# Memory attention with w_mq folded into the keys and w_mo into the values

## The chip, the cores and the metric

The program runs on the eight cores of one Trainium2 chip. Each core works on one batch element by itself, so the cores share memory bandwidth and nothing else. The metric is the time in microseconds (us) that the slowest core takes for one execution.

## The reference, cut to what matters

Per batch element, x is 2048 tokens of 1024 values and mem is 256 tokens of 1024. One layer is computed: token mixing (forgetting attention and chunked attention side by side, then an output projection), attention to the memory, and a squared-ReLU MLP. Each part has an RMSNorm before it and one behind it, and is added to the residual. The part that the change touches:

```python
h = rmsnorm(x, g_mem_pre)
mem_n = rmsnorm(mem, g_mem_kv)
q = (h @ w_mq).reshape(B, S, 4, 256)          # four heads of 256
k = (mem_n @ w_mk).reshape(B, M, 4, 256)
v = (mem_n @ w_mv).reshape(B, M, 4, 256)
logits = einsum('bshd,bmhd->bhsm', q, k) / 16
p = softmax(logits)
y = einsum('bhsm,bmhd->bshd', p, v).reshape(B, S, 1024) @ w_mo
x = x + rmsnorm(y, g_mem_post)
```

A head has 256 dimensions and the memory has 256 tokens, so the product of `w_mq` and the keys of the four heads is a 1024 x 1024 matrix, and so is the product of the values and `w_mo`. Neither depends on the query.

## The kernel before

The 2048 tokens are four blocks of 512 (I or J = 0 to 3). Activations are kept transposed in bfloat16 (`actT`, 8 tiles of 128 x 512). A matmul takes a 128 x 128 stationary tile and streams up to 512 columns into one of eight PSUM banks. The weights come in slabs of 1024 x 512: float32 in DRAM, bfloat16 in the four buffers `wsl`, cast by the transfer. All slabs are loaded by the POOL queue in one fixed order; a slab's load waits until the last matmul on its buffer's former slab is done, and every load behind it waits too. The small slabs of the chunked attention's queries (`wcq`) are in the same queue. Inputs, outputs and the rows of the gains (`gbc`) go over the SP queue, also in a fixed order.

The order of the work is written out ahead of time. `schedule()` makes one list of units; every engine goes through it in that order, with semaphores between the engines. In stage J the attention of block J is cut into slots (`sb`: probabilities times values of the slot before; `sa`: scores, then an exponential on ScalarE and masks on VectorE), and the dense work is cut into beats with a weight. `merge` lays the slots evenly over the weights. In stage 0 the dense work is the projections of block 1 and the keys of the memory (`kk`). In stage J from 1 on it is the f2 part of the MLP of block J-2, then `front_beats(J-1)` and the f1 part of block J-1. The stage `last` has no attention; the pieces of f2 of block 2 are laid between the beats of block 3.

`front_beats` holds, for block I: the first site (`op` with site mix: the output projection; `ob`: residual; `xa`, `xb`, `tr`: the norm of the next part, normalised on ScalarE and VectorE, transposed on TensorE, multiplied by the gain on VectorE, L1074), and then memory attention:

- `kk` (stage 0) and `vv` (block 0, as fill in the border beats of the first site): keys and values of the memory, into `kmT` and `vm`.
- `q`: eight units of eight matmuls; evacuated with the factor 1/16 by VectorE (L1095).
- `ms`: the scores of a head, two banks of two matmuls of `kmT` with `qT`; the exponential on ScalarE (L965).
- `mn`: the sums of the exponentials by two matmuls with ones, then Ln and Exp on ScalarE for the reciprocal.
- `mp`: probabilities times values, two banks of two matmuls; VectorE multiplies by the reciprocal (L1226) while it evacuates.
- `op` with site mem: the projection by `w_mo`, eight units of eight matmuls, then the site like the first.

All matmuls but those on `sb`, f2 and the transposes stand in the helper line L646; f2 is L836, `sb` L751, the transposes L656 and L763.

## Time and profile before

| | |
|---|---|
| median of three runs | 1169.14 us |
| the three runs | 1166.35, 1169.14, 1278.17 us |
| profiled execution | 1164.88 us |
| its span on the slowest core | 1163.3 us |
| span of the other cores | 1150.7 to 1162.5 us |
| TensorE busy | 1025.8 us (88%) |
| VectorE busy | 558.1 us (48%) |
| ScalarE busy | 585.0 us (50%) |
| granted TensorE clock, mean of that core | 0.964 |
| bytes moved by its DMA queues | 152.85 MB |

Two of the three runs and the profiled execution lie within 0.4%. The profile is of the slowest core. Busy time of an engine is the union of its instructions; those of TensorE overlap, so their mean durations are longer than the spacing in which they are issued. The granted clock is a share of 2.4 GHz.

### The profile page before, as it was taken

Reading aid. Unit: us, or ns where it says so; the run is one execution under the profiler, and the core shown is the slowest. Engines: PE = TensorE matmul, PEld = TensorE weight load, DVE = VectorE, ACT = ScalarE, POOL = GpSimd, SP = SyncE. Lnnn points to the kernel's source line nnn. Section 1 sums busy time; section 2 is a strip of 40 time slices with the busy share of each in tenths; the row PEclk is TensorE's granted clock in tenths of the full one; section 3 lists DMA queues with packets and bytes.
Section 4 is the critical chain, followed back from the end, with each engine's and each line's share of the span. In section 5 each row is a group of like instructions: output and inputs, shape, how many; then the busy total and the mean of one; then the engine's idle time right before and its main releaser. Section 6 shows DMA issues by size and latency. Waiting matters only on the chain.

```text
span 1163.3 us, 23369 instructions; the slowest of 8 cores (1150.7 to 1163.3 us)
## 1 busy us (share of the span) xinstructions
PE 1025.8 (88%) x7677; PEld 600.2 (52%) x7776; DVE 558.1 (48%) x1229; ACT 585.0 (50%) x1425; POOL 93.3 (8%) x126
## 2 busy tenths in 40 slices
PE   2997879968999996896799999789799989989996
PEld 1543534434455783443444688344344656654585
DVE  2455555476652214736675210563666454374303
ACT  2445465666762454565665365467666342444211
POOL 1000101000000000000010001000000101010000
PEclk9998998989999999999799999999989999999998
DMA  9945969664786679793579667987288799979941
GB/s 210 196 59 93 179 102 158 97 100 92 112 135 116 118 120 206 160 144 46 109 128 145 119 119 116 203 156 118 26 181 134 134 164 182 144 103 194 174 92 73
DMA packets 96180, 152.85 MB, mean 131 GB/s; under 512 B 3264, under 2 KB 82368, under 8 KB 91840
## 3 DMA queue, kind: packets, MB, share of 16 engines
q0 software_dynamic: 86560, 117.46, 66.7%
q1 hardware_dynamic: 9072, 33.56, 8.8%
q8 instruction: 67, 1.10, 0.4%
q10 hardware_dynamic: 432, 0.32, 0.1%
q14 instruction: 49, 0.40, 0.1%
HBM read 260.40 MB, written 8.39 MB: 231 GB/s over the span
## 4 chain that ended last, share of the span: by engine, by line
PE 67%; ACT 12%; issue 8%; DVE 7%; DMA 4%; ACTq 1%; DVEq 0%; SPq 0%; POOL 0%; POOLq 0%
PE bank L646 46%; PE bank L836 17%; ACT pt L925 3%; PE bank L751 3%; DMA wsl<-w_in 2%; ACT arena L873 2%; DMA gbc<-g_mix_post 2%; ACT junk L945 2%; PE bank L656 1%; ACT pt L873 1%; ACTq L444 1%; DVE actT L1074 1%; DVE fkT L1216 1%; DVE xres L1216 1%; DVE arena L1063 1%
## 5 line engine op out<-in xcount | busy, mean ns | idle before, releaser
L646 PE MATMUL bank<-actT,wsl 128*128 128x512 bf16 x1514 | 355.1, 384 | 21.0 <-DMA wsl<-w_in 7.0
L646 PEld LDWEIGHTS bank<-actT,wsl 128*128 128x128 bf16 x1568 | 148.4, 99 | 200.9 <-issue 42.8
L925 ACT ACTIVATE pt<-bank,biasI 128x512 bf16<-128x512 f32 (+3 forms) x288 | 158.8, 635 | 101.3 <-PE bank L646 100.8
L646 PE MATMUL bank<-wsl,actT 128*128 128x512 bf16 x677 | 170.1, 401 | 28.5 <-DVE arena L1202 14.7
L836 PE MATMUL bank<-wsl,arena 128*128 128x256 bf16 x1664 | 190.9, 274 | 2.3 <-ACT pt L925 1.9
L836 PEld LDWEIGHTS bank<-wsl,arena 128*128 128x128 bf16 x1664 | 160.8, 98 | 33.8 <-issue 13.8
L978 ACT ACTIVATE f32p<-bank 128x512 f32<-128x512 f32 x128 | 76.3, 599 | 106.2 <-PE bank L646 103.8
L646 PEld LDWEIGHTS bank<-wsl,actT 128*128 128x128 bf16 x704 | 68.9, 102 | 115.7 <-issue 50.3
L1232 DVE TENSOR_TENSOR arena<-f32p 128x512 bf16<-128x512 f32 x128 | 87.8, 690 | 77.3 <-ACT f32p L978 76.3
L925 ACT ACTIVATE pt<-bank,small 128x128 bf16<-128x128 f32 (+3 forms) x192 | 85.4, 531 | 7.9 <-PE bank L646 6.7
L1290 POOL DMA_DIRECT2D wsl<-w_ff x54 | 38.7, 718 | 464.5 <-PE bank L646 373.7
L656 PE MATMUL bank<-cbf,arena 128*128 128x128 bf16 x336 | 28.8, 235 | 48.4 <-DVE arena L1063 37.7
L989 ACT ACTIVATE junk<-bank 128x256 bf16<-128x256 f32 x64 | 24.1, 385 | 81.7 <-PE bank L836 81.6
L1156 DVE TENSOR_TENSOR pt<-pt,cbf 128x128 bf16<-128x128 bf16 x192 | 37.6, 221 | 55.1 <-ACT pt L925 53.1
L1202 DVE TENSOR_TENSOR arena<-bank,gbc 128x512 f32<-128x512 f32 x48 | 32.9, 689 | 61.0 <-ACT junk L945 44.9
L1074 DVE TENSOR_TENSOR actT<-bank,small 128x1024 bf16<-128x1024 bf16 x48 | 58.5, 1218 | 3.8 <-PE bank L656 3.6
L945 ACT ACTIVATE junk<-bank 128x512 bf16<-128x512 f32 x64 | 38.2, 598 | 33.7 <-PE bank L646 33.7
L656 PEld LDWEIGHTS bank<-cbf,arena 128*128 128x128 bf16 x336 | 22.4, 105 | 62.0 <-issue 60.3
L1249 DVE TENSOR_TENSOR actT<-bank,gbc 128x512 f32<-128x512 f32 x16 | 11.1, 692 | 81.6 <-ACT junk L989 81.6
L646 PE MATMUL bank<-qz,fkT 64*128 64x512 bf16 (+3 forms) x320 | 46.5, 351 | 3.7 <-DVE actT L1249 1.1
L751 PEld LDWEIGHTS bank<-fv,pt 128*128 128x128 bf16 x1008 | 41.0, 98 | 12.6 <-issue 2.2
L1095 DVE TENSOR_SCALAR actT<-bank 128x512 bf16<-128x512 f32 x32 | 22.1, 692 | 48.9 <-PE bank L646 48.8
(151 smaller groups left out, 1107.1 us busy)
## 6 DMA issues: line engine op xcount, KB each, us to landing
wsl<-w_ff POOLq DMA_DIRECT2D x54, 1024.0 KB, 9.4
wsl<-w_in POOLq DMA_DIRECT2D x17, 1024.0 KB, 12.1
arena<-x SPq DMA_DIRECT2D x16, 512.0 KB, 8.6
wsl<-w_mq POOLq DMA_DIRECT2D x8, 1024.0 KB, 16.2
wsl<-w_mo POOLq DMA_DIRECT2D x8, 1024.0 KB, 15.4
xres<-x SPq DMA_DIRECT2D x12, 512.0 KB, 13.8
wsl<-w_out POOLq DMA_DIRECT2D x6, 1024.0 KB, 9.1
out<-xres SPq DMA_DIRECT2D x12, 512.0 KB, 8.5
```

Source lines behind the costliest of these rows:

```text
L646: inst = eng.matmul(out, lhsT=l, rhs=r, start=(first and i == 0), stop=(last and i == len(pairs) - 1))
L656: inst = eng.transpose(b[:, c, :], xn[:, c * 128:(c + 1) * 128], ident_bf)
L751: inst = eng.matmul(O[:, t * VW:t * VW + 65], lhsT=pt_of(u)[:, t * 128:(t + 1) * 128], rhs=vt[:, 2 * m + e, 0:65], start=(j == first and t ...
L836: inst = eng.matmul(b[:, c0:c0 + 256], lhsT=arena[:, kg * 16 + i, t * 128:(t + 1) * 128], rhs=wt[:, i, :], start=(opens and i == 0), stop= ...
L873: chain(eng.activation(out=xnp(site, I, t), in_=src, func=AF.Square, accum_out=c))
L925: eng.activation(out=pt_of(u)[:, n0:n1], in_=bank_of(u)[:, n0:n1], func=AF.Exp, bias=bias, scale=1.0).then_inc(s["ac_ex"], 1)
L945: eng.activation(out=junk[:], in_=bank_of(u)[:, :], func=AF.Square, accum_out=post_col(site, t, h)).then_inc(s["ac_ps"], 1)
L978: eng.activation(out=rl[:], in_=bank_of(u)[:, :], func=AF.Relu).then_inc(s["ac_rl"], 1)
L1074: eng.tensor_tensor(out=dst[:, :, t * 128:(t + 1) * 128], in0=b, in1=gb, op=ALU.mult).then_inc(s["dv_tr"], 1)
L1156: inst = eng.tensor_tensor(out=P[:, c0:c0 + w], in0=P[:, c0:c0 + w], in1=mk, op=ALU.mult)
L1232: eng.tensor_tensor(out=arena[:, f, :], in0=rl[:], in1=rl[:], op=ALU.mult).then_inc(s["dv_f1"], 1)
L1290: eng.dma_start(out=slab_buf(key), in_=slab_src(key)).then_inc(slab_sem(key)[0], 16)
```

## The change

- `w_mq` comes transposed from the host (`w_mqT`). `kw` multiplies it with the keys of a head: 16 units of four matmuls of 256 columns, evacuated with the gain of the norm before memory attention. `vk` computes the values transposed like the keys (8 units of eight matmuls of 256 columns, in stage 0), and `vw` multiplies them with `w_mo`: 16 units of two matmuls of 512 columns. `vv` goes.
- The evacuated tiles of `kw` and `vw` go in eight groups of four through a ring of three staging areas (`stage`: arena 0 to 7 and a part of `fkT`). SP stores each group to DRAM in bfloat16 (`store_folded`), in front of its loads of the gain row for memory attention. A group from the fourth on is evacuated only when the group three before it is stored.
- `q` multiplies the normalised input with the folded keys, and ScalarE takes the exponential straight from that bank, with the scale 1/16. `ms` and the evacuation of `q` go. In block 0 the exponentials wait for the stores of the groups 6 and 7, whose place they take.
- `mn` gets the product of probabilities and reciprocal on VectorE, from SBUF to SBUF. `mp` goes; `op` with site mem takes the normalised probabilities and the folded values.
- The loads of `q` and `mo` slabs read the folded matrices, in bfloat16 and contiguous in a partition. In block 0 they wait for the stores that they read.
- The gain of the memory norm is in the folded keys, so VectorE's evacuation of the transposes ahead of memory attention is a plain copy.
- `kmT` and `vm` have no memory of their own any more; a fifth slab buffer takes it (NW is 5).

```diff
-NW = 4
+NW = 5
...
-        beats += [(0.5, [("kk", dc)]) for dc in range(8)]
+        beats += [(0.5, [(name, dc)]) for name in ("kk", "vk") for dc in range(8)]
         return beats
     if I == 0:
-        fill = {"ck": [], "cv": [("vv", mt, h) for h in range(2) for mt in range(2)]}
-    beats += [(1.0, ([("fo", I - 1, 2 + c)] if c < 2 and I else []) + [u]) for c, u in enumerate(fill["ck"])]
+        vw = [("vw", h, hm) for h in range(2) for hm in range(8)]
+        beats += [(0.4, [("kw", hp, kq * 4 + k)]) for kq in range(2) for hp in range(2) for k in range(4)]
+        fill = {"ck": vw[:8], "cv": vw[8:]}
...
-    beats += [(1.0, [("q", I, dc)]) for dc in range(4)] + [(0.5, [("ms", I, 0)])]
...
+    for hm in range(8):
+        beats.append((1.0, [("q", I, hm)] + ([("mn", I, hm // 2 - 1)] if hm in (2, 4, 6) else [])))
+    beats.append((0.6, [("mn", I, 3)]))
     return beats + site_beats(I, "mem", "ff", [])
...
+        def kw(u):
...
+            for e in range(2):
+                dcs = [4 * hp + 2 * e + c for c in range(2)]
+                inst = mm(b[:, e * 256:(e + 1) * 256].rearrange("p (a b) -> p a b", b=64),
+                          [(wt[:, dc, (k % 4) * 128:(k % 4) * 128 + 128], kmT(dc)) for dc in dcs])
...
+        def vw(u):
...
+            mm(b[:, :], [(vmT(2 * hd + c)[:, mt * 128:(mt + 1) * 128], wt[:, 2 * hd + c, :]) for c in range(2)]).then_inc(s["pe_pj"], 1)
...
+        def q(u):
+            _, I, hm = u
+            if I == 0:
+                act.wait_ge(*spilled(6 + hm // 4))
+            act.wait_ge(s["pe_ms"], n["pe_ms", u[1:]])
+            eng.activation(out=mem_pt(I, hm // 2, hm % 2), in_=bank_of(u)[:, :], func=AF.Exp, scale=1.0 / 16).then_inc(s["ac_me"], 1)
...
+    def spilled(group):
+        return d[f"fold{group % 3}"], 16 * (group // 3 + 1)
+
+    def stage_free(eng, u):
+
+        group = T["stages"][u] // 4
+        if group >= 3:
+            eng.wait_ge(*spilled(group - 3))
+        elif group < 2:
+            last = (0, "chk", 3) + attn_items(0, "chk")[-1]
+            eng.wait_ge(s["pe_pv"], n["pe_pv", last])
...
+            if site == "mem":
+                eng.tensor_copy(out=dst[:, :, t * 128:(t + 1) * 128], in_=b).then_inc(s["dv_tr"], 1)
...
+        def mn(u):
             _, I, hd = u
-            mrd = mem_rd(("mn", I, hd))
+            mrd = mem_rd(u)
             dve.wait_ge(s["ac_mr"], n["ac_mr", u[1:]])
-            for c in range(2):
-                dve.wait_ge(s["pe_mv"], n["pe_mv", u[1:] + (c,)])
-                eng.tensor_tensor(out=oT[I][:, 2 * hd + c, :], in0=bank_of(u + (c,))[:, :], in1=mrd, op=ALU.mult).then_inc(s["dv_mo"], 1)
+            inst = None
+            for mt in range(2):
+                inst = eng.tensor_tensor(out=oT[I][:, 2 * hd + mt, :], in0=mem_pt(I, hd, mt), in1=mrd, op=ALU.mult)
+            inst.then_inc(s["dv_mo"], 1)
...
+            if key[0] in ("q", "mo"):
+                for group in ((key[2], key[2] + 2) if key[0] == "q" else (4 + 2 * key[2], 5 + 2 * key[2])):
+                    pool.wait_ge(*spilled(group))
...
+        def store_folded():
+            for group in range(8):
+                us = [u for u in T["stages"] if T["stages"][u] // 4 == group]
+                for u in us:
+                    sp.wait_ge(s[T["ev"][u]], n[T["ev"][u], u])
...
+                eng.dma_start(out=dst[:, k0 * 512:(k0 + 4) * 512].rearrange("p (k n) -> p k n", n=512), in_=src).then_inc(spilled(group)[0], 16)
```

## Rows read from the trace of the kernel before

**Rows 1.** The page: busy time, share, instructions; granted clock in tenths, in 40 slices.

```profile
PE 1025.8 (88%) x7677; PEld 600.2 (52%) x7776; DVE 558.1 (48%) x1229; ACT 585.0 (50%) x1425; POOL 93.3 (8%) x126
...
PEclk9998998989999999999799999999989999999998
```

**Rows 2.** The page: shares of the chain that ended last, by engine.

```profile
PE 67%; ACT 12%; issue 8%; DVE 7%; DMA 4%; ACTq 1%; DVEq 0%; SPq 0%; POOL 0%; POOLq 0%
PE bank L646 46%; PE bank L836 17%; ACT pt L925 3%; PE bank L751 3%; DMA wsl<-w_in 2%; ACT arena L873 2%; DMA gbc<-g_mix_post 2%; ACT junk L945 2%; PE bank L656 1%; ACT pt L873 1%; ACTq L444 1%; DVE actT L1074 1%; DVE fkT L1216 1%; DVE xres L1216 1%; DVE arena L1063 1%
```

**Rows 3.** The chain in order of time: start us, length us, what.

```profile
372.47 3.60 PE bank L836 x32
...
1041.17 10.74 PE bank L646 x49
```

**Rows 4.** Groups by form: count | busy us, mean ns | idle before us, releaser.

```profile
L646 PE MATMUL bank<-actT,kmT 128*128 128x512 bf16 x62 | 16.2, 379 | 0.2 <-issue 0.2
...
L646 PE MATMUL bank<-arena,vm 128*128 128x512 bf16 x48 | 12.8, 377 | 0.0
...
L1095 DVE TENSOR_SCALAR actT<-bank 128x512 bf16<-128x512 f32 x32 | 22.1, 692 | 48.9 <-PE bank L646 48.8
...
L1182 DVE TENSOR_SCALAR yn<-y,stat 128x512 bf16<-128x512 f32 x32 | 15.1, 513 | 25.9 <-ACT stat L939 25.8
...
L1232 DVE TENSOR_TENSOR arena<-f32p 128x512 bf16<-128x512 f32 x128 | 87.8, 690 | 77.3 <-ACT f32p L978 76.3
...
L1074 DVE TENSOR_TENSOR actT<-bank,small 128x1024 bf16<-128x1024 bf16 x48 | 58.5, 1218 | 3.8 <-PE bank L656 3.6
...
L965 ACT ACTIVATE arena<-bank 128x512 bf16<-128x512 f32 x24 | 13.0, 596 | 6.9 <-PE bank L646 6.8
```

**Rows 5.** Windows: stretch and length us, busy us per engine, granted clock, DMA share, GB/s.

```profile
134.00:153.00 19.00, 16.56 (x139) 11.08 (x140) 8.70 (x22) 7.18 (x22) 2.88 (x4) 1.00 1.09 174
153.00:200.00 47.00, 40.38 (x255) 18.96 (x257) 26.58 (x48) 27.01 (x66) 4.06 (x5) 0.89 0.80 121
```

**Rows 6.** The timeline of POOL: start us, length us, what, idle before and its releaser.

```profile
133.39 0.87 POOL L1290 DMA_DIRECT2D wsl<-w_out  x1 [13.93 <-PE bank L646]
139.18 0.87 POOL L1290 DMA_DIRECT2D wsl<-w_out  x1 [4.92 <-PE bank L646]
```

**Rows 7.** Transfers: count, KB each, median us to landing; the gain row within 0 to 240 us.

```profile
out<-xres SPq DMA_DIRECT2D x12, 512.0 KB, 8.5
out<-fkT SPq DMA_DIRECT2D x4, 512.0 KB, 2.6
gbc<-g_mix_post SPq DMA_DIRECT2D x1, 512.0 KB, 16.8
wcq<-w_cq POOLq DMA_DIRECT2D x12, 256.0 KB, 7.2
```

**Rows 8.** The timeline of TensorE: behind a gap, and an attention slot.

```profile
90.51 3.57 PE L646 MATMUL bank<-wsl,actT 128*128 128x512 bf16 x8 [4.24 <-DVE cv L1103]
...
195.54 0.65 PE L751 MATMUL bank<-fv,pt 128*128 128x65 bf16 x16
196.12 0.60 PE L646 MATMUL bank<-qz,fkT 64*128 64x512 bf16 x4
```

**Rows 9.** The timeline of ScalarE: the exponentials of an attention slot.

```profile
190.29 2.42 ACT L925 ACTIVATE pt<-bank,biasI 128x512 bf16<-128x512 f32 x4 [3.06 <-PE bank L646]
```

**Rows 10.** The timeline of TensorE: heads of the memory projection, blocks 0 and 2.

```profile
225.97 6.85 PE L646 MATMUL bank<-wsl,actT 128*128 128x512 bf16 x31 [0.60 <-DVE actT L1226]
...
816.18 5.34 PE L646 MATMUL bank<-wsl,actT 128*128 128x512 bf16 x23 [0.24 <-DVE actT L1226]
```

**Rows 11.** Waits on transfers (total us, times, longest), and TensorE's gap at one.

```profile
DVE arena L1202 <- DMA gbc<-g_mix_post: 16.0, 2, 9.4
PE bank L646 <- DMA wsl<-w_in: 7.0, 1, 7.0
...
463.21 7.62 PE L646 MATMUL bank<-wsl,actT 128*128 128x512 bf16 x23 [6.48 <-DVE arena L1202]
```

More of the change, by code:

```diff
@@ L141, in site_beats @@
              [xb[1], ob[2], op(3, 0)], [tr[1], xa[2], op(3, 1)]]
-    border = [[xb[2], ob[3]] + fill[0:1], [tr[2], xa[3]] + fill[1:2], [xb[3]] + fill[2:3], [tr[3]] + fill[3:4]]
-    return [(0.6, b) for b in beats] + [(0.8 if fill else 1.4, b) for b in border]
+    per = len(fill) // 4
+    fill = [fill[per * i:per * i + per] for i in range(4)]
+    border = [[xb[2], ob[3]] + fill[0], [tr[2], xa[3]] + fill[1], [xb[3]] + fill[2], [tr[3]] + fill[3]]
+    return [(0.6, b) for b in beats] + [(0.8 if per else 1.4, b) for b in border]
 def front_beats(I):
@@ L372, in tables @@
             signal("dv_po", u[1:])
-        elif k == "ms":
-            for mt in range(2):
-                signal("pe_ms", u[1:] + (mt,))
-                signal("ac_me", u[1:] + (mt,))
-                sits(u + (mt,), ("ac_me", u[1:] + (mt,)))
+        elif k == "q":
+            signal("pe_ms", u[1:])
+            signal("ac_me", u[1:])
+            sits(u, ("ac_me", u[1:]))
+            slab(("q", u[1], u[2] // 4), ("pe_ms", u[1:]))
         elif k == "mn":
@@ L562, in build, with kmT, vmT, stage @@
     RT = xresf[:, 2048:4096].rearrange("p (h q) -> p h q", h=8)
+    def kmT(dc):
+        return fv[:, 8 + dc // 2, 4 * (dc % 2):4 * (dc % 2) + 4, 0:64]
+    def vmT(dc):
+        return fkT[:, dc // 2, 1024 + dc % 2 * 256:1280 + dc % 2 * 256]
+    def stage(u):
+        i = T["stages"][u] % 12
+        return fkT[:, i - 8, 1536:2048] if i >= 8 else arena[:, i, :]
     hT = [actT[J % 3] for J in range(NSB)]
@@ L888, in evac @@
             if u[0] == "kk":
-                eng.copy(out=kmT[:, u[1], :], in_=b[:, 0:256]).then_inc(s["ac_ev"], 1)
-            elif u[0] == "vv":
-                eng.copy(out=vm[:, u[1], u[2] * 512:(u[2] + 1) * 512], in_=b[:, :]).then_inc(s["ac_ev"], 1)
-            elif u[0] == "q":
-                eng.mul(out=qT[u[1]][:, u[2], :], in_=b[:, :], mul=1.0 / 16).then_inc(s["ac_ev"], 1)
+                eng.copy(out=kmT(u[1]), in_=b[:, 0:256].rearrange("p (h d) -> p h d", d=64)).then_inc(s["ac_ev"], 1)
+            elif u[0] == "vk":
+                eng.copy(out=vmT(u[1]), in_=b[:, 0:256]).then_inc(s["ac_ev"], 1)
+            elif u[0] == "kw":
+                stage_free(act, u)
+                act.wait_ge(d["small"], 16)
+                gain = gcol[:, GC["mem"] + u[2]:GC["mem"] + u[2] + 1]
+                eng.mul(out=stage(u), in_=b[:, :], mul=gain).then_inc(s["ac_ev"], 1)
+            elif u[0] == "vw":
+                stage_free(act, u)
+                eng.copy(out=stage(u), in_=b[:, :]).then_inc(s["ac_ev"], 1)
             else:
@@ L959, in ob @@
             eng.activation(out=post_col(site, t, 4), in_=post_col(site, t, 3), func=AF.Exp, scale=-0.5).then_inc(s["ac_pr"], 1)
[L961 to L965 removed]
+        def q(u):
+            _, I, hm = u
+            if I == 0:
+                act.wait_ge(*spilled(6 + hm // 4))
+            act.wait_ge(s["pe_ms"], n["pe_ms", u[1:]])
+            eng.activation(out=mem_pt(I, hm // 2, hm % 2), in_=bank_of(u)[:, :], func=AF.Exp, scale=1.0 / 16).then_inc(s["ac_me"], 1)
         def mn(u):
```

132 lines of the change are left out of this document (66 added, 66 removed).

## The prediction

> **What bounds the kernel now.** I read the page first. TensorE is busy 88% of the span at a granted clock of eight to ten tenths [rows 1], and the chain that ended last lies on it for 67%, more than half of that in one helper line [rows 2]. Then I took the pace of a dense stretch from the chain in order of time: 49 matmuls of 512 columns take 10.74 us (0.219 us each) and 32 of 256 columns 3.60 us (0.1125 us each) [rows 3]. The means of 379 ns in the grouped rows [rows 4] are the latencies of overlapping instructions, so a removed matmul is priced by the pace and not by its mean. About 140 us of the span are left in which TensorE is idle, and some of the busy time runs at the lower clock: at 90.51 us, after a gap of 4.24 us, eight matmuls take 3.57 us [rows 8], where the dense pace makes 1.75 us. So fewer matmul columns shorten the kernel, if they go from dense stretches, and every new gap costs itself and up to about 1.7 us of lower clock (1.2 instead of 2.4 GHz) behind it.
>
> **Matmuls removed.** Per query block `ms` issues 16 matmuls of 512 columns and `mp` 16: 128 over four blocks (62 of the 64 of `ms` are recorded, and all 48 of `mp` in the first three blocks [rows 4]). `vv` loses 32. Together 160 x 0.219 = 35.0 us.
>
> **Matmuls added.** `vk` 64 of 256 columns, `kw` 64 of 256, `vw` 32 of 512: 128 x 0.1125 + 32 x 0.219 = 21.4 us. Net -13.6 us, with the same number of instructions. By place: +7 us in the first attention stage (`vk`), about 0 in the second (`kw` and `vw` against `vv`, `ms` and `mp` of block 0), and -7 us in each of the blocks 1, 2 and 3. `q`, `mn` and the output projection keep their counts. The rows of `ms` and `mp` show no wait of note around them, so I take their time as wholly on the path.
>
> The Trainium skill ("TensorE: Matmul & The Clock Gate", section on the back-to-back issue gap) gives a sustained pace of about 131 ns for 512 columns and 81 ns for 128. By it 160 x 0.131 would go and at least 32 x 0.131 + 128 x 0.081 come, a saving of at most 6.4 us as an estimate. The trace does not agree: 219 ns [rows 3].
>
> **VectorE and ScalarE.** VectorE loses 32 evacuations of `q` (0.692 us [rows 4]) and 32 of `mp` of the same shape and gets 32 products from SBUF to SBUF, between the 0.513 us of a scaled copy and the 0.690 us of a product of two float32 tiles [rows 4]. That is about 24 us of VectorE less. It is busy 48%, so I count nothing for it. The gain leaves the transposes' evacuation ahead of memory attention (1.218 us, 16 times [rows 4]). A plain copy may take as long, or as little as half; one of each four lies on the path, so 0 to -2.4 us, taken as 0. ScalarE does the same exponentials. The evacuations of `kw` and of the first eight `vw` go to both engines in turn: 12 x 0.596 us on ScalarE [rows 4] beside four attention slots of 2.42 us [rows 9] make 17 us. TensorE has 24 units of 0.44 us, four slots of some 1.25 us (0.65 + 0.60 [rows 8]) and one projection of 1.7 us: also 17.5 us. No engine takes over there, but there is no slack either.
>
> **The staging ring.** Folded pieces wait in three groups of four tiles until SP has stored them. 24 units in 17.5 us are a group in 2.9 us. Group 3 is to be evacuated 8.8 us after the first, store 0 is issued at 2.9 us, so it has 5.9 us to land. Stores of the same 512 KB landed in 8.5 us (12 output tiles), in 2.6 us in the quiet tail, and the slowest transfer of this queue early on took 16.8 us [rows 7]. With 8.5 us the wait is 2.6 us; behind it in their queues are the attention exponentials on ScalarE and the masks on VectorE, and `sb` on TensorE waits for those, so it reaches TensorE and brings the low clock: +4 us. Groups 4 and 5 then find their stores landed. Bounds 0 and +13 us; I take the median row. Stores 6 and 7 also gate the exponentials of `q` 0 and `q` 4 of block 0: between piece 13 and q0's end lie some 7 us of TensorE work, so +1 us.
>
> **The queues.** On SP the eight stores stand ahead of the load of the memory gain row. It is then issued near the first `q` and wanted some 22 us later; transfers of its size took 8.5 to 16.8 us: nothing. On POOL the folded slabs wait for their stores, and the cq and f1 slabs behind them wait too. The third cq slab stands behind the last of them and has about 15 us left, against 7.2 us to land [rows 7]: nothing, but this is thin.
>
> **Slab traffic.** From the first `k` slab to the first `mix` projection seven slabs were loaded and ten will be. The engines of the DMA are full there (share 1.09 at 174 GB/s in 134 to 153 us [rows 5]), a slab each 6 us. Three more are 18 us, against 17.9 us of new matmuls ahead of that point (7.2 + 7.2 + 3.5), and the fifth buffer moves one slab into a quiet stretch. `out` slabs were issued at 133 and 139 us [rows 6] and now come after `vk`, close to their use. I take +1 us, bounds -2 and +10.
>
> **Fill and heads.** In block 0 the border of the first site gets 16 matmuls of 512 columns instead of 32 as fill, where there were gaps already (153 to 200 us: 40.4 us busy of 47, at a clock of 0.89 [rows 5]): +1 us. At the head of the second site, `mp` used to stand between the last sum and the projection. Now it is q7, `mn`, projection: `mn` waits for an exponential of 0.6 us, and the projection's last two steps for Ln, Exp and two products, some 2.5 us, of which 1.3 us lie under its first six steps. The gaps at this place were 0.60 us in block 0 and 0.24 us in block 2 [rows 10]. Block 1 has nothing between (+2 us), the others an attention slot or a piece of f2 (+0.3 us each). I take +3 us, bounds 0 and +8.
>
> **Gains beside.** Twelve q and mo slabs of the blocks 1 to 3 come as bfloat16 with half the bytes to read. Waits for slabs hardly exist (7.0 us, once, at the very first slab [rows 11]); the gain row's two waits of 16.0 us in VectorE come from such traffic [rows 11]: -2 us. In the last block there are nine beats instead of eighteen for the same f2 pieces, so both borders get more fill: -1.5 us.
>
> Sum: -13.6 + 5 + 1 + 1 + 3 - 2 - 1.5 = -7.1 us. The profiled execution took 1164.88 us (span 1163.3 and 1.6 around it), which gives 1157.8; the undisturbed runs shown are 1.5 and 4.3 us above it. I say 1158.
>
> **Rivals.**
> *Nothing is left of it.* The early slabs and the ring together cost what the matmuls save (10 + 5): 1165 us. For it: the DMA engines full from 100 us on, and buffers that free late. Against it: no wait for a slab in that stretch before.
>
> *The ring turns it slower.* If stores land as late as the 16.8 us row, group 3 waits 10.9 us, group 6 finds its ring free, but q0 and q4 wait about 9 us for stores 6 and 7 with every exponential behind them, and both gaps bring the low clock: 11 + 9 + 3.5 instead of 5, so 1158 + 18 = 1176 us. It decides from a landing of about 12 us on. For it: the DMA share at that time. Against it: the median of 8.5 us, and two stores at most in flight. The Trainium skill ("DMA: Bandwidth & Descriptors", anatomy of one DMA) says that the receipt of a write dominates a transfer's fixed cost and can be surprisingly long when the target is HBM. No row isolates the receipt; 2.6 us in the tail bounds it.
>
> *More than the matmuls goes.* The waits for the gain row (16.0 us in VectorE, 6.48 us of gap in TensorE at the longer one [rows 11], with the low clock behind it) fall away through the deeper prefetch and lighter slabs, and the ring hides: -13.6 - 10 + 1 = 1142 us. Against it: that row is issued late by SP, behind the stores of output tiles, and this does not change.
>
> *The folding doesn't take the work away* has no ground: the units are gone from the program.
>
> **How the numbers follow.** Forecast 0.52, nothing left 0.18, slower 0.12, more 0.18. Its own range is 1152 to 1163; up to the middle of the outer cases it becomes 1143 to 1173. Two per cent, about what a measurement of this kernel can tell from no change, is 23 us: below 1142 lies half of the third rival and little else, 0.11; above 1188 the far end of the second, 0.04.
>
> **What would show it.** Right: matmul records about 7,700 as before, TensorE busy about 12 us less, the span of each of blocks 1 to 3 shorter by 5 to 7 us, the second projection of attention starting 15 to 20 us later, one gap of 2 to 4 us within the `kw` units. Wrong: ScalarE waiting more than 5 us for a store, TensorE waiting for `mo1` or `out` slabs, blocks 1 to 3 not shorter, or gaps of more than 2 us ahead of each memory projection.

## The result and the profile after

The changed kernel takes 1173.53 us (median of 21 runs), the kernel before 1169.63 us (21 runs). The ratio is 1.0032, 95% interval 1.0022 to 1.0042: a small but certain loss of some 3.8 us. The forecast was 1158 us with a range of 1143 to 1173, so it was wrong: the time lies above the range, and the change went the other way. Some executions show a pair of cores, or the four cores of one die, at a lower granted clock and take longer, which lifts some medians, most of all those of the kernel before on the chips A, B and D below; the ratios leave out executions with a slowed die, and the column "mean core" below leaves out slowed pairs too.

The page of the kernel after, to be held against [rows 1, 2]: busy times, granted clock, and the chain that ended last.

```profile
PE 1026.1 (88%) x7776; PEld 601.4 (51%) x7776; DVE 539.1 (46%) x1215; ACT 595.6 (51%) x1443; POOL 91.3 (8%) x130
...
PEclk9998998798999999999799999999979999999998
...
PE 67%; ACT 11%; DMA 8%; issue 7%; DVE 6%; ACTq 1%; DVEq 0%; POOL 0%; SPq 0%; POOLq 0%
PE bank L663 44%; PE bank L854 18%; DMA wsl<-w_out 3%; ACT pt L949 3%; PE bank L788 3%; DMA wsl<-w_in 2%; ACT junk L969 2%; ACT arena L891 2%; DMA wcq<-w_cq 1%; PE bank L673 1%; DVE xres L1262 1%; DMA gbc<-g_mix_post 1%; ACT junk L1014 1%; ACTq L451 1%; DVE actT L1114 1%
```

TensorE has 13.6 us less of dense matmuls to do and is busy just as long (1025.8 us before). On the chain, transfers went from 4% to 8%, and two names are new in its list: the slabs of `w_out` and of `w_cq`. VectorE lost 19 us of its busy time.

To find the place, I took from each core's timeline the start of the first square over f2's sums of each block, and averaged the differences over the cores (us). "Start" runs to block 0's mark, "block 1" from there to block 1's, and so on; "rest" runs to the end of the span. Two profiles of the changed kernel show the scatter.

| kernel | start | block 1 | block 2 | block 3 | rest |
|---|---|---|---|---|---|
| before | 377.2 | 289.3 | 259.0 | 176.1 | 56.3 |
| after | 403.3 | 278.6 | 257.9 | 169.4 | 56.7 |
| after, again (ctrl) | 400.9 | 278.3 | 257.9 | 169.4 | 56.7 |

There are two places to explain. The start costs 24 to 26 us where 14 to 15 were summed, and block 2 gives back 1 us where blocks 1 and 3 give 11 and 7.

**The start.** TensorE's timeline on core 1 of the kernel after, the gaps over 2.7 us between 160 and 262 us: start us, length us, what, idle before and its releaser.

```profile
176.68 0.34 PE L663 MATMUL bank<-qz,fkT 64*128 64x128 bf16 x2 [3.17 <-ACT arena L914]
...
187.80 3.23 PE L663 MATMUL bank<-actT,wcq 128*128 128x512 bf16 x8 [4.60 <-ACT fkT L917]
...
197.90 3.30 PE L663 MATMUL bank<-wsl,actT 128*128 128x512 bf16 x8 [4.28 <-DMA wsl<-w_out]
...
257.48 2.30 PE L663 MATMUL bank<-actT,wcq 128*128 128x512 bf16 x8 [2.86 <-DMA wcq<-w_cq]
```

The first two releasers are ScalarE's evacuations of `kw` and `vw`; ScalarE's own timeline says what those waited for, the stores of the staging ring:

```profile
175.84 1.26 ACT L914 ACTIVATE arena<-bank,small 128x512 bf16<-128x512 f32 x2 [3.74 <-DMA folded_k<-arena]
...
187.07 0.58 ACT L917 CAST fkT<-bank 128x512 bf16<-128x512 f32 x1 [4.92 <-DMA folded_k<-fkT]
```

So there are four gaps, 14.9 us together, and behind the two over 4 us eight matmuls take 3.2 to 3.3 us where the dense pace makes 1.75. Two gaps belong to the ring, one to a slab, one to `w_cq`. The two of the ring stand on all eight cores, 7.5 to 10.0 us together. The slab's (over 1.5 us) stands on the cores 1, 2 and 6 only, and the one of `w_cq` on the cores 1, 2, 5 and 6, which are the four that reach block 0's mark last (404.8 to 408.7 us; the others 398.1 to 400.9). The windows to be held against [rows 5] (those are of the slowest core, these of core 1), and the transfers issued from 130 to 200 us with their count, size and median us to landing:

```profile
134.00:153.00 19.00, 16.70 (x156) 12.79 (x157) 8.56 (x26) 6.14 (x16) 3.49 (x4) 1.00 1.12 150
153.00:200.00 47.00, 31.73 (x214) 16.50 (x212) 18.38 (x35) 22.53 (x48) 3.39 (x5) 0.90 1.19 179
```

```profile
q0 software_dynamic: 8039, 8.46, 86.7%
q1 hardware_dynamic: 1614, 3.76, 29.2%
...
wsl<-w_mqT POOLq DMA_DIRECT2D x2, 1024.0 KB, 18.1
wsl<-w_mo POOLq DMA_DIRECT2D x2, 1024.0 KB, 28.5
wsl<-w_out POOLq DMA_DIRECT2D x2, 1024.0 KB, 33.8
...
folded_k<-arena SPq DMA_DIRECT2D x3, 512.0 KB, 12.0
...
folded_k<-fkT SPq DMA_DIRECT2D x1, 512.0 KB, 13.8
folded_v<-arena SPq DMA_DIRECT2D x1, 512.0 KB, 15.0
folded_v<-fkT SPq DMA_DIRECT2D x1, 512.0 KB, 14.7
```

In the same window of the kernel before, core 1, the DMA engines stood idle from about 162 to 169 us and once more near 177, and the same slabs took:

```profile
q0 software_dynamic: 8088, 8.17, 83.2%
q1 hardware_dynamic: 560, 2.01, 8.5%
...
wsl<-w_out POOLq DMA_DIRECT2D x2, 1024.0 KB, 10.7
```

The DMA share of 153 to 200 us rose from 0.80 to 1.19. A store lands in 12 to 15 us, not in 8.5, and a slab of `w_out` in 34 us, not 11. Of the rise between 130 and 200 us, most is SP's queue, whose share went from 8.5% to 29.2%, while POOL's went from 83.2% to 86.7%: the stores came on top of a POOL queue that was busy before. The chain in order of time runs along a slab of `w_out` for 38.71 us and later through the POOL queue: the `folded_v` store lands, the waiting slab load is issued at 238.86 us, and the cq slab only behind it.

```profile
158.95 38.71 DMA wsl<-w_out
...
234.64 3.69 DMA folded_v<-arena
...
238.86 0.51 POOL wsl L1340
239.37 0.88 POOL wsl L1340
240.25 17.09 DMA wcq<-w_cq
```

The Trainium skill ("DMA: Bandwidth & Descriptors", section on issuing engines not being separate DMA queues) says that transfers started by any engine run on the same 16 DMA engines and interleave. The trace agrees: SP's stores and POOL's slabs, on two queues, took 29.2% and 86.7% of the same engines, and both land late.

**Block 2.** On core 1 of the kernel after, TensorE's timeline shows four gaps in the f2 part of block 1, in which attention slots of stage 3 stand between the sums; the kernel before has none over 0.5 us there:

```profile
694.09 0.59 PE L663 MATMUL bank<-qz,fkT 64*128 64x512 bf16 x3 [1.12 <-DVE actT L1296]
713.70 0.62 PE L663 MATMUL bank<-qz,fkT 64*128 64x512 bf16 x3 [1.43 <-DVE actT L1296]
735.45 0.59 PE L663 MATMUL bank<-qz,fkT 64*128 64x512 bf16 x3 [1.13 <-DVE qz L1296]
755.05 0.62 PE L663 MATMUL bank<-qz,fkT 64*128 64x512 bf16 x3 [1.43 <-DVE f32p L1296]
```

That part takes 66.0 us on every core instead of 61.0, and the stretch from the second site to block 2's f2 (the relu part) takes 116.9 instead of 112.2. Memory attention's beats weigh less in the schedule now (8.6 in all instead of 13.2 for a block), so the ScalarE slots are dealt out otherwise: 19, 4, 5, 5 slots in the four parts of stage 3, instead of 18, 4, 7, 5 (f2, first site, memory attention, second site; the rest falls into f1). My prediction had no step for that.

### The profile page after: what moved, and what is told of

Its sections match the earlier page's. It is cut to its first block, busy times and chain, and to the rows that moved or that the text cites. A ratio compares the mean times of both kernels' runs of the same rounds, so it can differ in the third digit from the quotient of the medians.

```text
span 1171.8 us, 23499 instructions; the slowest of 8 cores (1161.3 to 1171.8 us)
## 1 busy us (share of the span) xinstructions
PE 1026.1 (88%) x7776; PEld 601.4 (51%) x7776; DVE 539.1 (46%) x1215; ACT 595.6 (51%) x1443; POOL 91.3 (8%) x130
## 3 DMA queue, kind: packets, MB, share of 16 engines
q1 hardware_dynamic: 10992, 37.75, 10.7%
## 4 chain that ended last, share of the span: by engine, by line
PE 67%; ACT 11%; DMA 8%; issue 7%; DVE 6%; ACTq 1%; DVEq 0%; POOL 0%; SPq 0%; POOLq 0%
PE bank L663 44%; PE bank L854 18%; DMA wsl<-w_out 3%; ACT pt L949 3%; PE bank L788 3%; DMA wsl<-w_in 2%; ACT junk L969 2%; ACT arena L891 2%; DMA wcq<-w_cq 1%; PE bank L673 1%; DVE xres L1262 1%; DMA gbc<-g_mix_post 1%; ACT junk L1014 1%; ACTq L451 1%; DVE actT L1114 1%
## 5 line engine op out<-in xcount | busy, mean ns | idle before, releaser
L663 PE MATMUL bank<-actT,wsl 128*128 128x512 bf16 x1600 | 372.8, 386 | 20.4 <-DMA wsl<-w_in 6.5
L663 PEld LDWEIGHTS bank<-actT,wsl 128*128 128x128 bf16 x1600 | 152.1, 99 | 210.9 <-issue 50.0
L663 PE MATMUL bank<-wsl,actT 128*128 128x512 bf16 x736 | 180.1, 397 | 15.8 <-DVE arena L1248 6.9
L854 PE MATMUL bank<-wsl,arena 128*128 128x256 bf16 x1600 | 182.3, 273 | 2.6 <-ACT pt L949 2.6
L854 PEld LDWEIGHTS bank<-wsl,arena 128*128 128x128 bf16 x1600 | 154.0, 98 | 33.4 <-issue 13.9
L663 PEld LDWEIGHTS bank<-wsl,actT 128*128 128x128 bf16 x736 | 72.0, 101 | 108.2 <-issue 38.6
L788 PE MATMUL bank<-fv,pt 128*128 128x65 bf16 x1008 | 43.7, 194 | 1.4 <-DVE pt L1202 1.4
L1114 DVE TENSOR_TENSOR actT<-bank,small 128x1024 bf16<-128x1024 bf16 x32 | 39.0, 1218 | 1.5 <-PE bank L673 1.4
## 6 DMA issues: line engine op xcount, KB each, us to landing
wsl<-folded_k POOLq DMA_DIRECT2D x8, 1024.0 KB, 14.2
wsl<-w_out POOLq DMA_DIRECT2D x7, 1024.0 KB, 10.2
```

Of the source, the lines that this page charges most:

```text
L663: inst = eng.matmul(out, lhsT=l, rhs=r, start=(first and i == 0), stop=(last and i == len(pairs) - 1))
L788: inst = eng.matmul(O[:, t * VW:t * VW + 65], lhsT=pt_of(u)[:, t * 128:(t + 1) * 128], rhs=vt[:, 2 * m + e, 0:65], start=(j == first and t ...
L854: inst = eng.matmul(b[:, c0:c0 + 256], lhsT=arena[:, kg * 16 + i, t * 128:(t + 1) * 128], rhs=wt[:, i, :], start=(opens and i == 0), stop= ...
L1114: eng.tensor_tensor(out=dst[:, :, t * 128:(t + 1) * 128], in0=b, in1=gb, op=ALU.mult).then_inc(s["dv_tr"], 1)
```

## The experiments

Three theories. **Traffic:** the start is bound by the DMA engines from 130 to 200 us, and the ring is only the place where it shows first. **Ring:** the three stage areas themselves cost the time (my prediction's larger term). **Slots:** the loss in block 2 is the other slot layout and not the folded matmuls.

The ratios are to the kernel before on the same chip. Variants are compared with each other by the last column, the mean span of the cores with a granted clock of at least 0.955; for the kernel before it is 1161.6, 1161.2, 1163.2 and 1161.7 us on the chips A to D. The columns of marks are averaged over the same cores. The changed kernel itself ran on the chips B and D; its mean core was 1163.2 and 1164.4 us there, and 1165.9 in the first comparison, so differences of 2 us between chips say little.

| run | chip | median us | ratio, 95% | start | block 1 | block 2 | block 3 | mean core |
|---|---|---|---|---|---|---|---|---|
| ring5 | A | 1174.33 | 0.9906 (0.9876–0.9935) | 399.9 | 278.5 | 258.1 | 169.0 | 1160.4 |
| light | A | 1159.83 | 0.9808 (0.9788–0.9827) | 389.9 | 278.3 | 258.0 | 169.4 | 1153.4 |
| cqfirst | A | 1167.61 | 0.9872 (0.9850–0.9893) | 400.3 | 278.0 | 258.2 | 170.0 | 1163.3 |
| latevw | A | 1163.63 | 0.9870 (0.9813–0.9927) | 395.2 | 277.6 | 258.1 | 169.6 | 1156.9 |
| ctrl | B | 1171.46 | 0.9959 (0.9913–1.0005) | 400.9 | 278.3 | 257.9 | 169.4 | 1163.2 |
| combo | B | 1162.43 | 0.9900 (0.9859–0.9941) | 396.8 | 277.8 | 258.2 | 169.2 | 1158.3 |
| oldpace | B | 1171.17 | 0.9986 (0.9937–1.0035) | 399.5 | 284.8 | 251.0 | 170.8 | 1163.2 |
| allfix | B | 1168.39 | 0.9950 (0.9908–0.9992) | 397.4 | 286.7 | 251.3 | 170.7 | 1162.0 |
| pace2 | C | 1159.84 | 0.9926 (0.9902–0.9950) | 398.3 | 278.5 | 252.7 | 170.5 | 1155.4 |
| early | C | 1152.15 | 0.9849 (0.9822–0.9875) | 388.6 | 277.9 | 251.6 | 170.1 | 1145.6 |
| nofold | C | 1152.81 | 0.9848 (0.9822–0.9873) | 374.6 | 283.3 | 263.7 | 168.8 | 1146.1 |
| nw4 | C | 1187.00 | 1.0148 (1.0124–1.0173) | 407.7 | 280.3 | 264.1 | 169.8 | 1178.7 |
| befpace | D | 1183.02 | 1.0130 (1.0051–1.0208) | 377.2 | 291.6 | 268.0 | 175.7 | 1168.8 |
| best | D | 1148.46 | 0.9840 (0.9821–0.9860) | 388.4 | 277.5 | 251.0 | 170.7 | 1144.6 |
| ctrl2 | D | 1175.40 | 1.0012 (0.9944–1.0079) | – | – | – | – | 1164.4 |

**ring5**: five stage areas instead of three (two more in free places of the arena). One of the new areas is wanted by the norm ahead of memory attention, so ScalarE now waits there for the store of group 3.

```diff
-        return d[f"fold{group % 3}"], 16 * (group // 3 + 1)
+        return d[f"fold{group % 5}"], 16 * (group // 5 + 1)
...
-        if group >= 3:
-            eng.wait_ge(*spilled(group - 3))
+        if group >= 5:
+            eng.wait_ge(*spilled(group - 5))
...
+            if site == "mem" and I == 0:
+                act.wait_ge(*spilled(3))
```

> The changed kernel with five staging areas instead of three (two more pieces of the arena that are free there), so that only the groups 5 to 7 wait for a store. In the changed kernel ScalarE and VectorE wait 2.8 to 4.9 us at the groups 3 to 5, and TensorE has gaps of 3.2 and 4.6 us behind that, each followed by matmuls at the lower clock. Theory A, the ring of three is a large part of the loss: both gaps go, the first mix projection starts 8 to 10 us earlier, the kernel takes 6 to 9 us less than the changed one, a ratio to the kernel before of 0.995 to 0.998. Theory B, the slab traffic sets the time and the ring only takes its place: the gaps move to the w_out and mo1 slabs, the first mix projection starts at most 3 us earlier, ratio 1.001 to 1.003.

The two ring gaps are gone. TensorE's timeline on core 5 shows what took their place:

```profile
196.89 3.57 PE L665 MATMUL bank<-wsl,actT 128*128 128x512 bf16 x8 [15.65 <-DMA wsl<-w_out]
```

One gap of 15.65 us: the first step of the projection comes at 179.35 us, and the second, which reads the second slab of `w_out`, at 196.89; on that core of the kernel after it came at 196.23. There the ring's waits lay under the wait for the slab. So it is on five cores (gaps of 10.2 to 15.7 us), whose start stays at 405 us. On the cores 0, 3 and 7 the slab came with 4.0 us of gap or less, and their start is 389 to 395 us instead of 398 to 401. The mean falls by 1 to 3 us, and the slowest core, which is what counts, gains nothing in this profile.

**light**: only an eighth of each of the four raw slabs (`mqT`, `mo1`) is loaded; the rest of them is left out, so the output is another one.

```diff
+            elif key[0] in ("mqT", "mo1"):
+                eng.dma_start(out=slab_buf(key)[:, 0:1, :], in_=slab_src(key)[:, 0:1, :]).then_inc(slab_sem(key)[0], 16)
```

> The changed kernel with only one eighth of each of the four raw slabs for folding (mqT and mo1) loaded; the rest of their buffers keeps older weights, so this leaves out most of their load and the folded values are other values. 3.5 MB less traffic between 137 and 185 us, nothing else changed. Theory B, traffic: stores land in 4 to 8 us instead of 12 to 15, the ring waits shrink to 1 us, the gap of 4.3 us for the w_out slab goes, ratio 0.993 to 0.996. Theory A, the ring alone: stores still take some 10 us and the ring waits stay over 2 us each; only the slab gap goes, ratio 0.999 to 1.001.

The start shortens by 11.0 us and the mean core by some 10 (1163.3 in cqfirst, on the same chip), with every matmul, store and ring area in place. On core 6 its gaps in the stretch of the ring shrink to 1.77 and 1.72 us, and stores land in 5.7 to 12.1 us. This is the traffic theory's mark: less load from POOL frees SP's stores.

**cqfirst**: the third cq slab is issued ahead of the folded slabs that wait for their stores.

```diff
+    early = [x for x in loads if x[0] == ("cq", 1, 2)][0]
+    loads.remove(early)
+    loads.insert([x[0] for x in loads].index(("mo", 0, 1)), early)
```

> The changed kernel with the third small query slab of block 1 moved ahead of the second folded value slab in the POOL queue, so that it does not wait for the last store. Theory C, the POOL queue's order costs: the gap of 2.9 us for it and the low clock behind it go, 2 to 4 us less than the changed kernel, ratio 0.9995 to 1.0015. If the slab is late because the transfers in front of it are long and not because it is issued late, the gap shrinks by at most 1 us: ratio 1.002 to 1.0035.

The wait for `w_cq` (2.86 us on core 1) is gone from the timeline. On average the mark stays, 400.3 against 400.9 us, and so does the mean core. But the wait had stood on the cores that end last: the scatter of the marks over the cores (standard deviation) falls from 3.0 us in ctrl to 1.9, and in the executions that the ratios use the slowest core's median is 1167.4 us, against 1170.2 in ctrl and 1173.4 in the first comparison. These are other chips, so the expected gain of 2 to 4 us on the slowest core is likely but not shown.

**latevw**: all `vw` units come after the first mixing projection instead of half before it.

```diff
-        fill = {"ck": vw[:8], "cv": vw[8:]}
+        fill = {"ck": [], "cv": vw}
```

> The changed kernel with all sixteen vw units as fill in the border beats of the first site of block 0 (four per beat) instead of eight ahead of the site and eight in the border. The mo1 slabs come behind the w_out slabs then. Theory B, traffic: the crowded stretch is spread, the gap at the w_out slab goes, the first mix projection starts 10 to 14 us earlier than in the changed kernel (3.5 us of that are work only moved), ratio 0.996 to 0.999. Theory A, ring: the groups 4 to 7 now come close together in the border, the wait there grows as much as it shrinks ahead of the site, ratio 1.001 to 1.005.

It takes no work out of the start and shortens it by 5.7 us: the first mixing projection begins 14 us earlier, and the later stores fall into a stretch with less traffic (on core 1 those of `folded_v` land in 4.3 to 5.2 us). One ring gap stays (2.3 to 7.0 us), the other and the slab's are gone.

**ctrl** is the changed kernel; **combo** has ring5, cqfirst and latevw together; **oldpace** gives the beats of memory attention of blocks 1 to 3 about their old weight; **allfix** is combo with oldpace.

```diff
-        beats.append((1.0, [("q", I, hm)] + ([("mn", I, hm // 2 - 1)] if hm in (2, 4, 6) else [])))
-    beats.append((0.6, [("mn", I, 3)]))
+        beats.append((1.55 if I else 1.0, [("q", I, hm)] + ([("mn", I, hm // 2 - 1)] if hm in (2, 4, 6) else [])))
+    beats.append((0.8 if I else 0.6, [("mn", I, 3)]))
```

> The changed kernel itself, as a control beside the variants of this call: on the chip of the first four variants the kernel before ran with one pair of cores at a lower clock, so the variants have to be compared with the changed kernel on the same chip, core by core. Both theories: the mean span of undisturbed cores within 1162 to 1169 us, the first mix projection at 190 to 196 us, the slowest core's time 1170 to 1175 us.

> Five staging areas, the third small query slab ahead of the second folded value slab, and all vw units in the border of the first site, together. Theory B, slab traffic ahead of the first site: with five areas alone the gap only moved to the w_out slab (15.7 us, it landed at 197 us either way); here w_out stands before mo1 and the ring does not wait, so the gaps of 5.9 us (ring) of the variant with late vw and the one for the small slab go: time 8 to 12 us under the variant with late vw alone is not possible since its lost time there is some 8 us in all; 4 to 7 us under it, 1156 to 1160 us. Theory A, ring waits only: no further gain from the order, 1160 to 1164 us.

> The changed kernel with the weights of the q beats of the blocks 1 to 3 set so that their sum is that of the kernel before (8 x 1.55 + 0.8 = 13.2): as many attention slots then fall on each stretch outside them as before. In the changed kernel four gaps of 1.1 to 1.4 us stand in the f2 part of stage 3, where scores wait for a bank that an f2 sum has just given up; the kernel before has none there. Theory D, the new interleaving costs some 4 to 5 us in stage 3: these gaps go, 3 to 6 us less than the control, all of it between the f2 part of block 1 and the first site of block 2. If the gaps come from the slabs' timing instead, they stay: 0 to 1 us less.

> The combined variant with the q beat weights of the previous one as well. If the losses are independent: 3 to 6 us less than the combined variant, 1151 to 1157 us, a ratio to an undisturbed kernel before of 0.985 to 0.992. If the interleaving hides another wait elsewhere: no less than the combined variant.

ctrl came out as expected. combo is no better than latevw alone (1158.3 and 1156.9 us, on two chips), but this doesn't clear the ring. The wait for group 3, at most 2 us in ring5, costs more here: with `vw` moved, the norm comes while that group's store is under way. Core 0 of combo:

```profile
188.58 1.06 ACT L898 ACTIVATE arena<-xres 128x1024 bf16<-128x1024 f32 x1 [8.98 <-DMA folded_k<-arena]
...
193.32 1.01 PE L678 MATMUL bank<-cbf,arena 128*128 128x128 bf16 x8 [10.76 <-DVE arena L1109]
```

ScalarE waits 5.2 to 9.2 us for that store on six of the eight cores. combo took a ring gap away and put a gap for another store in its place. oldpace does in block 2 what the slot theory says: the four gaps go, 61.0 and 111.8 us are back, and the block is 6.9 us shorter. But block 1 takes 6.5 us more with the same weights and eats it. Neither oldpace nor allfix gained the 3 to 6 us expected of it. So the old weights aren't the right ones for every block.

**pace2** is combo with the heavier beats in block 2 alone (`1.55 if I == 2 else 1.0`).

> The combined variant (five staging areas, small query slab first, late vw) with the heavier q beats in block 2 only. With them in all later blocks the stretch of stage 3 from f2 to f1 lost 9 us and the one of stage 2 gained 8 us, so the sum was nothing. Theory D, the interleaving acts stage by stage: only the gain is left, slowest core some 1153 to 1156 us against 1162.6 of the combined variant. If the two are coupled (slabs or rows that shift with it): 1158 to 1163 us.

Block 2 falls to 252.7 us, block 1 stays at 278.5. From combo the mean core gains 2.9 us; block 2 itself got 5.5 shorter. The median of 1159.84 us lies in the range expected if the blocks are coupled.

**early** is pace2 with the first slab of `mqT` loaded at about 65 us, into a buffer used once (the part of `fv` for later tokens), with the memory keys moved to another place for it and the five stage areas taken in another order. With that order the norm ahead of memory attention waits for the store of group 0 instead of group 3.

```diff
+        if key == ("mqT", 0):
+            slab_at[key] = (NW + 3, 1)
+            loads.append((loads[5][0], 5.5, key, None))
+            continue
...
+            fv[:, 8:16, :, :].rearrange("p a h d -> p (a h d)")[:, 0:4096].rearrange("p (k n) -> p k n", n=512)]
...
-        return fv[:, 8 + dc // 2, 4 * (dc % 2):4 * (dc % 2) + 4, 0:64]
+        return fkT[:, dc // 2, 1536 + dc % 2 * 256:1792 + dc % 2 * 256]
...
+            if site == "mem" and I == 0:
+                act.wait_ge(*spilled(0))
```

> The previous variant with one more slab buffer for a single use: the first mqT slab goes into the half of fv that is free until stage 2, and is loaded in the quiet stretch at 65 us instead of 137 us (keys of the memory and the last staging group lie in fkT instead; the column of ones in that half of fv is written again behind it). Theory B, slab traffic between 130 and 200 us is the bound: with one slab less there (6 us at 174 GB/s) the second w_out slab lands earlier, the first site of block 0 takes 22 us instead of 30, 4 to 7 us less than the previous variant. Theory A, the waits come from the stores and the work itself: at most 1 us less.

The start goes from 398.3 to 388.6 us and the mean core from 1155.4 to 1145.6: nearly ten, where 4 to 7 were expected. The bytes are the same, and one slab of a megabyte on chip is moved 70 us ahead. But the edit did a second thing. In pace2 TensorE still stood 10.4 to 10.8 us behind the wait for group 3 on the cores 0, 2 and 5, and 4.3 to 5.6 us at a slab of `w_out` on the cores 1 and 3; in early and best both are gone, and neither ScalarE nor VectorE waits over 1 us for a store. How much of the ten belongs to the moved slab and how much to the moved wait was not tested. Window 130 to 200 us on core 1 of the same kernel (run best) and of the kernel after, and the slabs of `w_out` in it:

```profile
130.00:200.00 70.00, 59.19 (x506) 37.30 (x506) 39.51 (x87) 42.51 (x106) 6.28 (x9) 1.00 1.01 179
...
wsl<-w_out POOLq DMA_DIRECT2D x2, 1024.0 KB, 17.9
```

```profile
130.00:200.00 70.00, 51.59 (x410) 31.90 (x411) 28.88 (x66) 30.39 (x68) 7.39 (x10) 0.93 1.16 176
```

TensorE gets 506 matmuls through instead of 410 (the kernel before: 433), at a granted clock of 1.00 instead of 0.93.

**nofold** leaves the folding out (`kw`, `vw`, the raw slabs, the stores), and reads the slabs of `q` and the output from float32 weights in every block, so the output is another one.

```diff
-            return folded_d[kind][key[2]].rearrange("p (k n) -> p k n", n=512)
+            return wview(w_mqT_d if kind == "q" else w_mo_d)[:, :, key[2] * 512:(key[2] + 1) * 512]
```

> Leaves out the folding: no kw, no vw, no raw slabs for them and no stores; q multiplies with the transposed query weights and the projection with w_mo as they come, in float32 and cast by the load, so the output is another one. It shows what the four blocks gain when the folding costs nothing. By counts it lacks 128 matmuls of 512 columns against the kernel before and has the new interleaving: -28.0 us of matmuls and +5 us of gaps in stage 3: mean span of undisturbed cores 1136 to 1142 us against 1161 before. If the blocks give less than the matmuls (theory E, the heads of the sites take it back): 1145 to 1150 us.

It prices two things. In the start it stands 15.3 us under light, and 14.2 of that are by count the matmuls of `kw` and `vw`: with the raw slabs out of the way, eight stores, their ring and their gates cost about 1 us more than the heavier slabs that nofold reads there. And in the blocks 1 and 2, where it differs from the kernel after only in the slabs it reads (for each partition eight pieces of 512 values in float32 instead of one of 4096 in bfloat16), it is 4.7 and 5.8 us longer. These 10.5 us cover the 4 to 10 by which its mean core of 1146.1 us lies above the 1136 to 1142 expected. Its transfers on core 1 from 400 to 680 us, and behind them those of the kernel after:

```profile
gbc<-g_mem_post SPq DMA_DIRECT2D x1, 512.0 KB, 13.8
```

```profile
wsl<-folded_k POOLq DMA_DIRECT2D x2, 1024.0 KB, 7.7
wsl<-folded_v POOLq DMA_DIRECT2D x2, 1024.0 KB, 5.8
...
gbc<-g_mem_post SPq DMA_DIRECT2D x1, 512.0 KB, 8.7
```

The same slabs as float32 land there in 15.1 and 13.6 us. Type and layout changed together, so the two aren't told apart. The lighter slabs were the gain that I had set at 2 us.

**nw4**: four slab buffers instead of five (`NW = 4`).

> The changed kernel with four slab buffers instead of five (the space of the fifth stays unused). Theory B: every slab of the crowded stretch is issued one slab's use later, the first site of block 0 waits longer: 5 to 12 us more than the control's 1170 us. Theory A, the traffic is bound by the ring: 0 to 3 us more. If the fifth buffer's deeper prefetch costs by crowding the gain rows: up to 2 us less.

It costs 15 us of mean core, more than the 5 to 12 expected and more than the start shows (+4 to +7): block 2 gets 6 us longer too. The slab's gap in the first projection is up to 6.74 us (core 3). So the fifth buffer that the change brought is worth having.

**befpace** is the kernel before with block 2's beats of memory attention made lighter, so that stage 3 has the slots of the kernel after: 19, 4, 5, 5.

```diff
+    if I == 2:
+        beats = beats[:-18] + [(w * 8.6 / 13.2, u) for w, u in beats[-18:]]
```

> The kernel before, nothing folded, with one edit: the beats of memory attention in block 2 are counted 8.6/13.2 as heavy when stage 3's beats are dealt out over the ScalarE slots, so that its slots fall where they fall in the changed kernel (19, 4, 5, 5 instead of 18, 4, 7, 5). Theory D, that the interleaving of stage 3 alone costs the time that was lost there: the stretch of f2 of block 1 goes from 61 to 66 us with four gaps of TensorE of some 1.1 to 1.4 us each, the relu part before f2 of block 2 from 112 to about 116.5 us, memory attention's part shorter by 3 to 8 us since beats have left it, and the whole is slower by 2 to 8 us, a ratio of 1.002 to 1.007. Rival, that the loss comes from the folded matmuls themselves: no gaps, 61 and 112 us stay, ratio 1.000 within 0.002.

With nothing folded, the f2 part goes from 61.0 to 66.0 us and the relu part from 112.2 to 115.9, with gaps of the same length and releaser on core 1:

```profile
694.77 0.62 PE L648 MATMUL bank<-qz,fkT 64*128 64x512 bf16 x3 [1.43 <-DVE actT L1251]
716.51 0.59 PE L648 MATMUL bank<-qz,fkT 64*128 64x512 bf16 x3 [1.13 <-DVE qz L1251]
736.12 0.62 PE L648 MATMUL bank<-qz,fkT 64*128 64x512 bf16 x3 [1.43 <-DVE f32p L1251]
```

(the fourth stands at 675.15 us). Block 2 takes 268.0 instead of 259.0 us and the mean core 7.1 us more. The slots alone do it. (The ratio of 1.0130 lies above the 1.002 to 1.007 expected; its interval is wide.) Memory attention's part did not get shorter, which I had expected with beats leaving it. Against this kernel the change saves 10.1 us in block 2: the loss there hid a full gain.

**best** is early once more, beside **ctrl2**, the changed kernel, on the same chip.

> The same kernel as the run named early (mqT of layer 0 loaded at about 65 us into a buffer used once, w_cq's loads ahead of the waiting slab loads, vw built one stage later, the heavier beats of block 2), on this chip beside the kernel before. Theory: the gain of early over before was 1.5% in undisturbed runs, so the ratio is 0.983 to 0.987 here and about 1152 us. Rival, that a part of it was the state of the other chip: 0.990 or more.

> The changed kernel as it is, on the same chip as the two above. Both theories: a ratio of 1.002 to 1.005 against the kernel before, about 1173 us, so that the version named best stands 20 us under it. If it comes out under 1.000, the difference between the two kernels depends on the chip and what was said of its cause is smaller than it looks.

best holds: 1148.46 us, 0.9840 of the kernel before, and 20 us under ctrl2 in the mean core. It beats both kernels. The ratios of ctrl and ctrl2, 0.9959 and 1.0012, have intervals to either side of 1 and don't settle the sign of the change; that rests on the first comparison of 21 runs each.

## Why the prediction was wrong

**The base** took 4.7 us of the miss of 15.5. I made the sum against the profiled execution of 1164.88 us; 21 runs of the same kernel have their median at 1169.63.

**Matmuls, right as far as they can be told apart.** Block 3, where lighter slabs gave nothing (nofold), shortened by 6.7 us of the 7 summed. Block 1 shortened by 10.7, and block 2 by 10.1 against the same slots (befpace), which is less than 7 and the slabs' 4.7 and 5.8 together: the two gains don't simply add. The latency of 379 ns in place of the chain's pace would have given 12 us a block. "TensorE busy about 12 us less" failed: 1026.1 us. Eight matmuls behind a new gap take 3.2 to 3.3 us instead of 1.75, which gives back a part; in best, without those gaps, it is 1018.1.

**Slab traffic, the step that failed**: +1 us taken, with bounds of -2 and +10. Measured 11.0, for most of the four raw slabs (light). I weighed three more slabs at 6 us each against new matmuls and left out the eight stores of 512 KB, which run on the same engines. I counted 17.9 us of new matmuls ahead of the first mix projection; it began 38 us later (191.8 us on average instead of 153.5). I also read "no wait for a slab there before" as slack, where the kernel before had no more than some idle slices after 162 us. The start's excess of 23.7 us (ctrl) adds up as: matmuls +7.4, raw slabs +11.0 (light), stores, ring and gates +1.1 (nofold under light, less 14.2), and +4.2 that nofold keeps against before beyond its own count of matmuls (fill and head, summed at 1.3). Two profiles of one kernel differ by 2.4 us in this stretch, so the small terms are no better than that. The 1.1 is the price of the stores with the slabs out of the way; no run takes the stores out and leaves the slabs in, so within the 11.0 the share of the collision with them is open.

**The ring**, +5 us: the place was right, the meaning wrong. Stores landed in 12 to 15 us, past the point of 12 us from which the rival of the slower ring was to decide; TensorE's gaps were 3.17 and 4.60 us instead of one of 2.6, and the exponentials of `q` were not held. But ring5 shows that on five of eight cores both stood under a later slab. I had priced the store from a row of output tiles elsewhere in the kernel, when its own row of transfers in a saturated stretch was to be had. The rival of the slower ring had the late stores right and the wait of 9 us for `q` wrong, so its 1176 us is near the result partly by luck.

**The queues**, nothing, "but this is thin": 2.86 us of gap came for the third cq slab, by the path described (landing 17.1 us against the 7.2 I took), on four of eight cores. On its removal the mean core didn't move (cqfirst); the slowest core probably gained.

**Lighter slabs**, -2 us: measured -4.7 and -5.8 in blocks 1 and 2 (nofold). Only waits of the gain row were counted: 16.0 us of them in VectorE before, 7.2 after (each on its slowest core). The waits that a slab's neighbours cause are in no row of their own. Here the rival of the larger gain saw something.

**Block 2's slots, a term that the sum lacked**: +8.9 us (befpace). The diff shows nine beats in place of eighteen with other weights, and I used that only for the last block's borders (-1.5, where block 3 gave 6.7 us, no more than its matmuls). Nothing computed in stage 3's self-attention changed, yet its place did.

**Small terms.** The product from SBUF takes 0.688 us, the upper end given; the plain copy of the transposes 0.684 instead of 1.218, nearly the half that I had allowed for. VectorE fell by 19 us instead of 24. At the head of the second site the projection's gap is 1.66 us in block 1 and 0.54 in block 2, near the 2 and 0.3 taken, but 1.66 in block 3, and in blocks 1 and 2 another gap of 1.46 and 1.61 stands ahead of it, where the sum of `mn` waits for the exponential. In all some 8 us of gaps instead of under 3: more than the +3 taken, within its bounds. By places (predicted, measured): start +14.5, +24 to +26; block 1 -6, -11; block 2 -8, -1; block 3 -8, -7. Two errors of opposite sign, the slabs' gain (10.5 us against 2) and the slots' loss (8.9 against none), nearly cancel, and the traffic is left.

**Still open**: why the heavier weights cost block 1 6.5 us; what the cq slab's wait is worth on the slowest core; what the stores cost with the raw slabs in place; how the ten us of early divide between the moved slab and the moved wait; and whether best needs its five stage areas.

## What to carry to other kernels

Where work is precomputed to save it later, write down every byte that it moves in its own stretch, stores included, and price a landing by that stretch's rows and not by the whole kernel's median; here, at a DMA share of 1.16, less load was worth 11 us where deeper staging alone gave 1 to 3. When a wait is found, look for a later one over it before fixing it, core by core: two ring gaps of 7.8 us went, and on five cores of eight a slab's took their place. When a fix brings a wait of its own, look for that one too: in combo ScalarE stood up to 9 us at it. And when units leave a schedule that is dealt out by weights, compare the slots of every stage before and after: a stage that the change doesn't touch can pay for it.

## What the runs showed that I had not expected

One megabyte's landing time went from 10.7 to 33.8 us while the bytes moved per second rose only from 147 to 176 GB/s on core 1 (130 to 200 us). The row of the kernel before:

```profile
130.00:200.00 70.00, 60.90 (x433) 31.57 (x432) 39.05 (x80) 36.93 (x94) 8.43 (x10) 0.95 0.92 147
```

In float32 and smaller pieces a slab of the same 1024 KB on chip landed in 15.1 us, in bfloat16 and one piece a partition in 7.7, and a 512 KB row on the other queue came 5.1 us sooner beside it. Cores also drifted apart in the crowded stretch: the start's standard deviation over eight cores is 1.6 us before, 4.0 after and 1.3 in best.
